# Grouped attention: exchanging partition rows by DMA copies or by matmuls with a permutation

## The chip, the cores and the metric

The kernel is one program on one core of a Trainium2 chip. The metric is the device time of one execution in microseconds; several executions are timed and the median is given. Beside them one execution is recorded by the hardware profiler, and the rows in this document are read from that record. TensorE (PE in the rows) does matmuls and loads its weights (PEld), VectorE is DVE, ScalarE is ACT, GpSimd is POOL, and SyncE (SP) here only issues DMAs.

## The reference

Two transformer blocks of two layers each run over 512 tokens of width 1024, all in float32. The change lies in the first block, in the attention branch of its mixer. Cut to that branch, each layer computes:

```python
h = rms_norm(x, norm_mix[l])
z = h @ w_in[l]                       # 2560 columns, split into ten parts
q_a = rms_norm(q_a.reshape(B, L, 8, 64), q_norm[l])
k_a = rms_norm(k_a.reshape(B, L, 2, 64), k_norm[l])
q_a = apply_axial_rope(q_a, row_cs, col_cs)
k_a = apply_axial_rope(k_a, row_cs, col_cs)
o_att = block_attention(q_a, k_a, v_a)   # 8 query heads, 2 key/value heads
...                                      # hgrn recurrence, conformer convolution
x = x + mix @ w_out[l]
x = x + square(relu(h @ w_mlp_in[l])) @ w_mlp_out[l]

def _rotate(x, cos, sin):                # on each half (32) of a head
    x1, x2 = x[..., :half], x[..., half:]     # 16 and 16
    return concatenate([x1 * c - x2 * s, x1 * s + x2 * c])
```

## The kernel before

Activations lie with features on the 128 partitions and the 512 tokens along the free dimension. A product of float32 precision is made of three matmuls on operands split into a high and a low part (w_hi, w_lo; H_hi, H_lo). Weights come in units of up to 1 MB: SP loads a unit into one of four raw slots (L2793) as soon as the unit four places earlier is done (L2783), ScalarE makes w_hi (L416), VectorE makes w_lo (L425), and TensorE multiplies (L447). `z_units` are the eight units of w_in behind the first two; each has two tiles of eight steps of three matmuls, and after each step `pe_unit` calls `weave`, so that there are 128 points.

`mixer_at` writes by hand which small step of the attention and of the convolution is placed at which point. TensorE, ScalarE and VectorE each go through the same list in order and do their part of a step, so that a wait in one step holds all that stands behind it on that engine. The steps around the change are:

- sum, root: squares of the heads are summed, and the reciprocal roots land in qk_rstd.
- spread i (L1081, L1222, L1224): TensorE spreads the factors of tile i over the partitions into bank 5; VectorE scales the tile into ROT and multiplies by the cosine table into ROT_COS. Tile 4 is the keys, tiles 0 to 3 are the queries (two heads each). The spreading waits until the scaling before it is done, since there is one bank 5.
- swap i (L1088, L1228, L1230): TensorE multiplies ROT by a fixed permutation, which exchanges neighbouring groups of 16 rows, into bank 6; VectorE multiplies by the signed sine table and adds the cosine part. It counts in qk_done.
- flip (L1088, L1234): the same with a permutation that exchanges the two halves of 64 rows of the rotated keys; VectorE copies bank 6 into k_flipped, since a query head on the lower 64 partitions needs its key head there too.
- vturn (L1095): TensorE transposes the values into bank 6, ScalarE copies them out.
- scores, turn, values, divide (L866, L877, L887; L928, L930, L902): attention by pairs of heads and blocks of 128 queries, from point 38 on. The first scores wait for all rotations.
- gated, tap (L1240, L1250): the convolution, 62 taps on VectorE, from point 36 on.

A second stream of small loads lies beside this: with most units SP also loads a quarter of a w_mod tile (L521, four DMAs of 128 KB) for the second block; GpSimd reduces it (L526 to L538) and TensorE sums it (L553) two units later. SP issues these in order between the units' weights.

Of the kernel before, what the change touches and what calls it, by code (L numbers as in the profile page):

```python
# [14 lines left out]
P = 128  # L15
# [4 lines left out]
DEPTH = 2  # L20
EPS = 1e-6
ALU = mybir.AluOpType
# [6 lines left out]
HEAD = 64  # L29
# [15 lines left out]
SLOTS, AHEAD, ACC_BANKS = 4, 2, 4  # L45
# [157 lines left out]
def build(nc, io):  # L203
    ctx = ExitStack()
    with ctx:
# [17 lines left out]
        Z = at("Z", y_at, [P, 20, L])  # L223
# [13 lines left out]
        COS = small("rope_cos", [P, L])  # L237
# [32 lines left out]
        def line(name):  # L270
            return Line(ctx.enter_context(nc.semaphore(name)))
# [114 lines left out]
        scaled, part_hi, plain = line("normalised"), line("rhs_hi_ready"), line("z_ready")  # L386
        relu_r, square_r, silu_r, mid_used = line("relu_ready"), line("square_ready"), line("silu_ready"), line("mid_used")
# [600 lines left out]
        def sync_all(who, name):  # L988
# [5 lines left out]
            else:  # L994
# [16 lines left out]
        ROT, ROT_COS, ROT_SIN = (Z[:, i, :] for i in (8, 9, 10))  # L1011
        QSTD, QRSTD = small("qk_std", [P, 40]), small("qk_rstd", [P, 40])
        CSTD, CCOL = small("conv_std", [P, NB]), small("conv_cols", [P, 2 * NB])
        (qk_sq, qk_sums, qk_std, qk_rstd, qk_spread, qk_scaled, qk_swapped, qk_done, conv_gate, conv_in, conv_part, conv_sums, conv_col,
         conv_spread, conv_less, conv_sq, conv_std, conv_rstd, conv_scaled, conv_out) = (line(n) for n in (
             "qk_squares_ready", "qk_sums_ready", "qk_std_ready", "qk_rstd_ready", "qk_rstd_spread", "qk_scaled", "qk_halves_swapped",
# [7 lines left out]
        def z_units(l):  # L1024
            return list(lin[("z", l)]) + list(lin[("zv", l)])
# [7 lines left out]
        def mixer_at():  # L1033
# [7 lines left out]
            for p, step in ((16, ("spread", 4)), (18, ("swap", 4)), (20, ("spread", 0)), (21, ("flip", 0)), (23, ("swap", 0)), (25, ("spread", 1)),  # L1041
                            (27, ("swap", 1)), (29, ("spread", 2)), (31, ("swap", 2)), (33, ("spread", 3)), (35, ("swap", 3))):
                put(p, step)
# [23 lines left out]
        def mixer_pe_step(pe, l, items, step):  # L1067
# [144 lines left out]
        def mixer_dve_step(dve, l, items, step):  # L1212
# [6 lines left out]
            elif kind == "spread":  # L1219
                dve.eng.wait_ge(qk_spread.sem, qk_spread.next(dve))  # L1220
                g = colp("q_norm", l) if i < 4 else colp("k_norm", l)
                ve.scalar_tensor_tensor(ROT, Z[:, i, :], g, banks[5][:], ALU.mult, ALU.mult).then_inc(qk_scaled.sem, qk_scaled.add())  # L1222
                dve.eng.wait_ge(qk_scaled.sem, qk_scaled.made)
                ve.tensor_tensor(ROT_COS, ROT, COS[:], ALU.mult).then_inc(dve.step.sem, dve.step.add())  # L1224
                dve.eng.wait_ge(dve.step.sem, dve.step.made)
            elif kind == "swap":
                dve.eng.wait_ge(qk_swapped.sem, qk_swapped.next(dve))
                ve.tensor_tensor(ROT_SIN, banks[6][:], SIN[:], ALU.mult).then_inc(dve.step.sem, dve.step.add())  # L1228
                dve.eng.wait_ge(dve.step.sem, dve.step.made)
                ve.tensor_tensor(Z[:, i, :], ROT_COS, ROT_SIN, ALU.add).then_inc(qk_done.sem, qk_done.add())  # L1230
                dve.eng.wait_ge(qk_done.sem, qk_done.made)
# [1535 lines left out]
        def _(eng):  # L2767
            sp = Lane(eng, "sp", None)
            prologue_sp(sp)
            for u, unit in enumerate(units):  # L2770
# [15 lines left out]
                for c, src, *k0 in unit["pieces"]:  # L2786
# [111 lines left out]
```

## Time and profile before

| | |
|---|---|
| median of 3 runs | 3816.25 us (3813.84 to 3819.67) |
| span of the profiled execution | 3819.2 us |
| TensorE busy | 3654.5 us, 96% |
| VectorE busy | 2094.7 us, 55% |
| ScalarE busy | 1377.0 us, 36% |
| GpSimd busy | 867.3 us, 23% |
| mean granted TensorE clock | 0.974 of full speed |
| DMA traffic | 377.75 MB, mean 99 GB/s |

Matmuls are pipelined: the duration of one row is longer than its distance to the next, so the pace of TensorE is read from start times. A bracket at the end of a row is the idle time ahead of it and the instruction that ended it. Where several instructions of one kind follow one another they stand in one row with their count, and the duration is that of all.

### The profile page before, as it was taken

The page shows a single profiled execution, that of the slowest core. Times are in us where ns is not written, and L with a number is a line of the kernel's source. Part 1 is how long each engine was busy: PE and PEld are TensorE (multiplying, and loading weights), DVE is VectorE, ACT ScalarE, POOL GpSimd, SP SyncE. Part 2 cuts the span into 40 slices and gives each one's busy share as a digit, 9 for nine tenths or more (in the row PEclk, how much of TensorE's full clock was granted, in tenths as well). Part 3 has the DMA queues.
Part 4 walks back from the last instruction along what each step waited for, and adds up shares of the span by engine and source line. Part 5 has one row for each costly group of instructions (what it writes and reads, how often), then busy time and mean ns, then how long its engine had stood idle before and what let it go on. Part 6 is the DMA issues. An engine that isn't in the chain of part 4 may idle for free.

```text
span 3819.2 us, 47920 instructions
## 1 busy us (share of the span) xinstructions
PE 3654.5 (96%) x19016; PEld 2946.7 (77%) x19016; DVE 2094.7 (55%) x2735; ACT 1377.0 (36%) x1839; POOL 867.3 (23%) x716
## 2 busy tenths in 40 slices
PE   8988999998899999999899999999989999989998
PEld 6667888766788878886677888788868778778887
DVE  5867443487744454456666435633564655665334
ACT  4764332276433232123663222322233334332222
POOL 2211655321065536552223620000000000000000
PEclk8999999999999999998999999999999999999999
DMA  5212555431265546663234643233322222222331
GB/s 148 78 40 71 149 147 139 100 78 42 68 151 146 137 115 160 145 144 74 52 77 102 162 118 94 77 101 98 99 71 79 72 65 85 63 65 80 101 95 67
DMA packets 564249, 377.75 MB, mean 99 GB/s; under 512 B 37297, under 2 KB 561162, under 8 KB 564026
## 3 DMA queue, kind: packets, MB, share of 16 engines
q1 hardware_dynamic: 564026, 374.69, 37.1%
q8 instruction: 151, 2.47, 0.3%
q14 instruction: 72, 0.59, 0.1%
HBM read 372.45 MB, written 2.17 MB: 98 GB/s over the span
## 4 chain that ended last, share of the span: by engine, by line
PE 79%; DVE 14%; ACT 4%; issue 3%; SPq 0%; DMA 0%; DVEq 0%; ACTq 0%
PE bank L447 62%; PE bank L455 3%; DVE conv_sum L1250 2%; PE bank L493 2%; DVE w_lo L425 2%; PE bank L866 1%; PE bank L487 1%; PE bank L488 1%; DVE norm_tmp L1709 1%; DVE std L928 1%; PE bank L2347 1%; ACT w_hi L416 1%; DVE norm_tmp L1703 1%; DVE X L1705 1%; DVE H_lo L1715 1%
## 5 line engine op out<-in xcount | busy, mean ns | idle before, releaser
L447 PE MATMUL bank<-H_hi,w_hi 128*128 128x512 f32 x2384 | 968.3, 406 | 5.0 <-DVE w_lo L425 1.8
L447 PE MATMUL bank<-H_hi,w_lo 128*128 128x512 f32 x2384 | 932.4, 391 | 0.0
L447 PE MATMUL bank<-H_lo,w_hi 128*128 128x512 f32 x2384 | 931.6, 391 | 0.0
L425 DVE TENSOR_TENSOR w_lo<-w_raw,w_hi 128x2048 fp32r<-128x2048 f32 (+3 forms) x285 | 657.1, 2306 | 148.4 <-ACT w_hi L416 140.7
L416 ACT ACTIVATE w_hi<-w_raw 128x2048 fp32r<-128x2048 f32 (+3 forms) x285 | 529.1, 1857 | 306.4 <-DMA w_raw<-in_ffn_w_up 131.3
L447 PEld LDWEIGHTS bank<-H_hi,w_hi 128*128 128x128 f32 x2384 | 448.3, 188 | 140.6 <-issue 49.0
L526 POOL TENSOR_TENSOR w_mod_raw<-w_mod_raw,silu_c 128x1024 f32<-128x1024 f32 x144 | 283.8, 1971 | 1185.7 <-DMA w_mod_raw<-in_w_mod 1139.6
L447 PE MATMUL bank<-U_hi,w_hi 128*128 128x512 f32 x1376 | 539.4, 392 | 3.7 <-DVE note L985 3.7
L447 PE MATMUL bank<-U_hi,w_lo 128*128 128x512 f32 x1376 | 535.8, 389 | 0.0
L447 PE MATMUL bank<-U_lo,w_hi 128*128 128x512 f32 x1376 | 535.6, 389 | 0.0
L447 PEld LDWEIGHTS bank<-H_hi,w_lo 128*128 128x128 f32 x2384 | 448.1, 188 | 96.7 <-issue 0.3
L447 PEld LDWEIGHTS bank<-H_lo,w_hi 128*128 128x128 f32 x2384 | 449.0, 188 | 90.8 <-issue 7.0
L1846 DVE TENSOR_TENSOR U_hi<-silu_gate,bank 128x512 fp32r<-128x512 f32 x88 | 60.5, 687 | 509.3 <-PE bank L447 499.5
L1833 ACT ACTIVATE silu_gate<-bank 128x512 f32<-128x512 f32 x88 | 52.6, 597 | 705.1 <-PE bank L447 700.8
L447 PEld LDWEIGHTS bank<-U_hi,w_hi 128*128 128x128 f32 x1376 | 258.4, 188 | 57.9 <-issue 4.2
L447 PEld LDWEIGHTS bank<-U_hi,w_lo 128*128 128x128 f32 x1376 | 258.3, 188 | 53.9
L447 PEld LDWEIGHTS bank<-U_lo,w_hi 128*128 128x128 f32 x1376 | 258.5, 188 | 52.3
L528 POOL TENSOR_TENSOR w_mod_raw<-w_mod_raw 128x512 f32<-128x512 f32 x144 | 211.3, 1467 | 11.3
L530 POOL TENSOR_TENSOR w_mod_raw<-w_mod_raw 128x256 f32<-128x256 f32 x144 | 158.3, 1099 | 11.3
L487 PE MATMUL bank<-H_hi,w_hi 128*128 128x512 f32 x320 | 135.5, 424 | 22.1 <-ACT H_hi L1681 12.1
L825 ACT ACTIVATE mid<-bank 128x512 f32<-128x512 f32 x64 | 38.3, 598 | 299.8 <-PE bank L447 278.5
L783 DVE TENSOR_TENSOR X<-X,bank 128x512 f32<-128x512 f32 x64 | 44.0, 687 | 172.3 <-PE bank L447 171.7
(368 smaller groups left out, 4681.1 us busy)
## 6 DMA issues: line engine op xcount, KB each, us to landing
w_mod_raw<-in_w_mod SPq DMA_DIRECT2D x576, 128.0 KB, 5.7
w_raw<-in_ffn_w_gate SPq DMA_DIRECT2D x88, 512.0 KB, 4.0
w_raw<-in_ffn_w_up SPq DMA_DIRECT2D x88, 512.0 KB, 5.5
w_raw<-in_dil_w_in SPq DMA_DIRECT2D x36, 1024.0 KB, 5.1
w_raw<-in_w_mlp_in SPq DMA_DIRECT2D x32, 1024.0 KB, 6.0
w_raw<-in_w_mlp_out SPq DMA_DIRECT2D x32, 1024.0 KB, 5.5
w_raw<-in_ffn_w_down SPq DMA_DIRECT2D x32, 1024.0 KB, 5.0
w_raw<-in_w_in SPq DMA_DIRECT2D x16, 1024.0 KB, 5.5
```

The source lines that it names most:

```text
L416: act.eng.activation(WH[u % SLOTS][:, 0:n], RAW[u % SLOTS][:, 0:n], ACT.Copy).then_inc(hi_done.sem, hi_done.add())
L425: dve.eng.tensor_tensor(WL[u % SLOTS][:, 0:n], RAW[u % SLOTS][:, 0:n], WH[u % SLOTS][:, 0:n].bitcast(F32), ALU.subtract).then_inc(lo_done. ...
L447: mm = pe.eng.matmul(bank[0:m, :], w[:, k, c0:c0 + m], r[:, k, :], start=(k == 0 and i == 0), stop=(k == kt - 1 and i == 2))
L455: mm = pe.eng.matmul(bank[:, jb * m:(jb + 1) * m], r[:, k, b * P:(b + 1) * P], w[:, k, c0:c0 + m], start=(k == 0 and i == 0), stop=(k == k ...
L487: pe.eng.matmul(banks[place][0:m, :], wh[:, k], rh[:, k, :], start=(k == 0), stop=False)
L493: mm = pe.eng.matmul(banks[place][0:m, :], w[:, k], r[:, k, :], start=(k == 0 and i == 0 and not halves), stop=(k == kt - 1 and w is wh an ...
L526: pool.eng.tensor_tensor(w[:], w[:], CSIL[:, 8 * part:8 * part + 8].unsqueeze(2).to_broadcast([P, DT, P]), ALU.mult).then_inc(pool.step.se ...
L528: pool.eng.tensor_tensor(w[:, 0:4], w[:, 0:4], w[:, 4:8], ALU.add).then_inc(pool.step.sem, pool.step.add())
L530: pool.eng.tensor_tensor(w[:, 0:2], w[:, 0:2], w[:, 2:4], ALU.add).then_inc(pool.step.sem, pool.step.add())
L1250: ins = ve.scalar_tensor_tensor(CONV[t][:, c0:c1], Z[:, ZA + t, c0 + s:c1 + s], w, CONV[t][:, c0:c1], ALU.mult, ALU.add)
L1833: act.eng.activation(SG[u % 2][:], bank[:], ACT.Silu).then_inc(free.sem, free.add())
L1846: dve.eng.tensor_tensor(UH[:, t, :], SG[u % 2][:], bank[:], ALU.mult).then_inc(dve.step.sem, dve.step.add())
```

## The change

The five swaps and the flip of each layer become DMA copies from SBUF to SBUF that SP issues (`sp_rotation`): eight copies of 16 rows by 512 columns for a swap, two of 64 rows for the flip. SP does this behind the weights of the unit `z_units(l)[0] + SLOTS`, and ahead of that unit's w_mod loads. It waits for each tile's scaling, issues its eight copies, and, behind the second tile's, waits for the rotated keys and issues the flip straight from Z into k_flipped. ROT, its exchanged copy and ROT_COS exist twice and are used in turn; each of the two has its own semaphore. VectorE waits for all eight copies and reads the exchanged rows from SBUF in place of bank 6. It has no copy into k_flipped any more. In the list of points the spreads move forward (16, 18, 22, 25, 29 in place of 16, 20, 25, 29, 33) and each swap stands behind the next tile's spread (20, 23, 26, 30, 34). TensorE does nothing at a swap. The turning of the values no longer waits for the rotations; the first scores wait for five rotations and for the two flip copies. Three semaphores that nothing used are no longer declared.

```diff
-        ROT, ROT_COS, ROT_SIN = (Z[:, i, :] for i in (8, 9, 10))
+        ROTS = [[Z[:, i, :] for i in three] for three in ((8, 10, 9), (6, 11, 7))]
+        ROT_SIN = Z[:, 12, :]
+        ROT_ORDER = (4, 0, 1, 2, 3)
+        halves_swapped, flipped = [line(f"qk_halves_landed{i}") for i in range(2)], line("keys_flipped")
+
+        def sp_rotation(sp, l):
+            for n, i in enumerate(ROT_ORDER):
+                rot, swapped, _ = ROTS[n % 2]
+                sp.eng.wait_ge(qk_scaled.sem, 5 * l + n + 1)
+                for r in range(0, P, 16):
+                    sp.eng.dma_start(swapped[r:r + 16, :], rot[r ^ 16:(r ^ 16) + 16, :]).then_inc(halves_swapped[n % 2].sem, halves_swapped[n % 2].add(16))
+                if n == 1:
+                    sp.eng.wait_ge(qk_done.sem, 5 * l + 1)
+                    for r in (0, HEAD):
+                        sp.eng.dma_start(KSW[r:r + HEAD, :], Z[HEAD - r:2 * HEAD - r, ZK, :]).then_inc(flipped.sem, flipped.add(16))
...
-            for p, step in ((16, ("spread", 4)), (18, ("swap", 4)), (20, ("spread", 0)), (21, ("flip", 0)), (23, ("swap", 0)), (25, ("spread", 1)),
-                            (27, ("swap", 1)), (29, ("spread", 2)), (31, ("swap", 2)), (33, ("spread", 3)), (35, ("swap", 3))):
+            for p, step in ((16, ("spread", 4)), (18, ("spread", 0)), (20, ("swap", 4)), (22, ("spread", 1)), (23, ("swap", 0)), (25, ("spread", 2)),
+                            (26, ("swap", 1)), (29, ("spread", 3)), (30, ("swap", 2)), (34, ("swap", 3))):
...
-            elif kind in ("swap", "flip"):
-                if kind == "swap":
-                    pe.eng.wait_ge(qk_scaled.sem, qk_scaled.next(pe))
-                pe.eng.wait_ge(qk_done.sem, qk_swapped.made)
-                te.matmul(banks[6][:], SWAP if kind == "swap" else FLIP, ROT if kind == "swap" else Z[:, ZK, :], start=True, stop=True).then_inc(
-                    qk_swapped.sem, qk_swapped.add())
+            elif kind == "swap":
+                return
             elif kind == "vturn":
-                pe.eng.wait_ge(qk_done.sem, 6 * (l + 1))
...
-                    pe.eng.wait_ge(qk_done.sem, 6 * (l + 1))
+                    pe.eng.wait_ge(qk_done.sem, 5 * (l + 1))
+                    pe.eng.wait_ge(flipped.sem, 32 * (l + 1))
...
             elif kind == "swap":
-                dve.eng.wait_ge(qk_swapped.sem, qk_swapped.next(dve))
-                ve.tensor_tensor(ROT_SIN, banks[6][:], SIN[:], ALU.mult).then_inc(dve.step.sem, dve.step.add())
+                _, swapped, rot_cos = ROTS[ROT_ORDER.index(i) % 2]
+                dve.eng.wait_ge(halves_swapped[ROT_ORDER.index(i) % 2].sem, halves_swapped[ROT_ORDER.index(i) % 2].next(dve, 16 * 8))
+                ve.tensor_tensor(ROT_SIN, swapped, SIN[:], ALU.mult).then_inc(dve.step.sem, dve.step.add())
...
-            elif kind == "flip":
-                dve.eng.wait_ge(qk_swapped.sem, qk_swapped.next(dve))
-                ve.tensor_copy(KSW[:], banks[6][:]).then_inc(qk_done.sem, qk_done.add())
...
+                for l in range(DEPTH):
+                    if u == z_units(l)[0] + SLOTS:
+                        sp_rotation(sp, l)
                 if u in mod_at:
                     sp_mod(sp, mod_at[u])
```

## Rows read from the trace of the kernel before

**Rows 1.** Page, part 4: the chain that ended last, by engine.

```profile
PE 79%; DVE 14%; ACT 4%; issue 3%; SPq 0%; DMA 0%; DVEq 0%; ACTq 0%
```

**Rows 2.** TensorE in time order, layer 0; start us, us, engine line operation.

```profile
72.05 1.09 PE L1081 MATMUL bank<-fixed,qk_rstd 128*64 128x128 f32 x16
...
74.57 1.02 PE L1088 MATMUL bank<-Z,fixed 128*128 128x512 f32 x2
...
75.66 0.40 PE L447 MATMUL bank<-H_lo,w_hi 128*128 128x512 f32 x1
75.89 0.40 PE L447 MATMUL bank<-H_hi,w_lo 128*128 128x512 f32 x1
...
76.91 1.09 PE L1081 MATMUL bank<-fixed,qk_rstd 128*64 128x128 f32 x16
...
82.97 1.76 PE L1088 MATMUL bank<-Z,fixed 128*128 128x512 f32 x2 [1.84 <-DVE k_flipped L1234]
...
87.00 1.09 PE L1081 MATMUL bank<-fixed,qk_rstd 128*64 128x128 f32 x16
...
101.92 0.63 PE L1095 MATMUL bank<-fixed,Z 128*128 128x128 f32 x4 [0.96 <-DVE Z L1230]
...
103.87 0.69 PE L866 MATMUL bank<-Z 64*128 64x512 f32 x1
```

**Rows 3.** TensorE in time order, layer 1, same columns.

```profile
745.10 1.09 PE L1081 MATMUL bank<-fixed,qk_rstd 128*64 128x128 f32 x16
...
755.28 1.10 PE L1088 MATMUL bank<-Z,fixed 128*128 128x512 f32 x2 [1.11 <-DVE k_flipped L1234]
...
772.62 0.63 PE L1095 MATMUL bank<-fixed,Z 128*128 128x128 f32 x4 [0.97 <-DVE Z L1230]
...
774.57 0.69 PE L866 MATMUL bank<-Z 64*128 64x512 f32 x1
```

**Rows 4.** Busy us by stretch: length, PE, PEld, DVE, ACT, POOL, clock, DMA, GB/s.

```profile
80.00:90.00 10.00, 8.16 (x38) 5.19 (x37) 5.57 (x7) 0.60 (x1) 4.31 (x4) 0.83 0.00 0
...
110.00:120.00 10.00, 9.08 (x55) 6.41 (x56) 9.47 (x12) 6.39 (x14) 0.00 (x0) 1.00 0.01 2
```

**Rows 5.** VectorE by line; duration min/median/max in ns, then first and last start.

```profile
L1224 DVE TENSOR_TENSOR Z<-Z,rope_cos x10: 691/693/1752, 74.0 to 769.4; 128x512 f32<-128x512 f32 x10
...
L1228 DVE TENSOR_TENSOR Z<-bank,rope_sin x10: 690/691/692, 75.7 to 771.1; 128x512 f32<-128x512 f32 x10
```

**Rows 6.** VectorE in time order, both layers; columns as in TensorE's.

```profile
73.26 0.75 DVE L1222 SCALAR_TENSOR_TENSOR Z<-Z,param_cols,bank 128x512 f32<-128x512 f32 x1 [2.48 <-PE bank L1081]
...
77.23 2.29 DVE L425 TENSOR_TENSOR w_lo<-w_raw,w_hi 128x2048 fp32r<-128x2048 f32 x1
...
746.31 0.75 DVE L1222 SCALAR_TENSOR_TENSOR Z<-Z,param_cols,bank 128x512 f32<-128x512 f32 x1 [4.01 <-PE bank L1081]
...
750.20 2.70 DVE L425 TENSOR_TENSOR w_lo<-w_raw,w_hi 128x2048 fp32r<-128x2048 f32 x1
```

**Rows 7.** SP's DMA issues in time order; the duration is the issuing of all.

```profile
5.43 0.43 SPq L2639 DMA_DIRECT2D param_rows<-in_norm_mix  x1
...
9.02 0.25 SPq L2639 DMA_DIRECT2D param_rows<-in_conv_ln_g  x1
...
59.44 3.73 SPq L521 DMA_DIRECT2D w_mod_raw<-in_w_mod  x4
...
71.90 2.06 SPq L521 DMA_DIRECT2D w_mod_raw<-in_w_mod  x4
```

**Rows 8.** DMA issues by kind: count, KB each, median us from issue to landing.

```profile
w_mod_raw<-in_w_mod SPq DMA_DIRECT2D x576, 128.0 KB, 5.7
...
bias_onehot<-in_onehot SPq DMA_DIRECT2D x1, 144.0 KB, 2.9
...
fixed<-in_fixed SPq DMA_DIRECT2D x1, 64.0 KB, 1.9
```

**Rows 9.** ScalarE in time order, layer 0, the split of a later unit.

```profile
120.83 1.92 ACT L416 ACTIVATE w_hi<-w_raw 128x2048 fp32r<-128x2048 f32 x1
```

More of the change, by code:

```diff
@@ L385, in build @@
             "sums_ready", "std_ready", "rstd_ready", "rstd_spread", "rstd_spread_used"))
-        scaled, part_hi, plain = line("normalised"), line("rhs_hi_ready"), line("z_ready")
-        relu_r, square_r, silu_r, mid_used = line("relu_ready"), line("square_ready"), line("silu_ready"), line("mid_used")
+        scaled, part_hi = line("normalised"), line("rhs_hi_ready")
+        square_r, silu_r, mid_used = line("square_ready"), line("silu_ready"), line("mid_used")
         s_ready, nmax_ready, p_ready, pn_ready, t_ready, pt_ready, pv_ready, o_used = (line(n) for n in (
@@ L1010, in build @@
         HEAD_SQ = [Z[:, i, :] for i in (18, 19, 12, 13, 11)]
-        ROT, ROT_COS, ROT_SIN = (Z[:, i, :] for i in (8, 9, 10))
+        ROTS = [[Z[:, i, :] for i in three] for three in ((8, 10, 9), (6, 11, 7))]
[12 more added lines that the diff above has]
+                        sp.eng.dma_start(KSW[r:r + HEAD, :], Z[HEAD - r:2 * HEAD - r, ZK, :]).then_inc(flipped.sem, flipped.add(16))
         QSTD, QRSTD = small("qk_std", [P, 40]), small("qk_rstd", [P, 40])
         CSTD, CCOL = small("conv_std", [P, NB]), small("conv_cols", [P, 2 * NB])
-        (qk_sq, qk_sums, qk_std, qk_rstd, qk_spread, qk_scaled, qk_swapped, qk_done, conv_gate, conv_in, conv_part, conv_sums, conv_col,
+        (qk_sq, qk_sums, qk_std, qk_rstd, qk_spread, qk_scaled, qk_done, conv_gate, conv_in, conv_part, conv_sums, conv_col,
          conv_spread, conv_less, conv_sq, conv_std, conv_rstd, conv_scaled, conv_out) = (line(n) for n in (
-             "qk_squares_ready", "qk_sums_ready", "qk_std_ready", "qk_rstd_ready", "qk_rstd_spread", "qk_scaled", "qk_halves_swapped",
+             "qk_squares_ready", "qk_sums_ready", "qk_std_ready", "qk_rstd_ready", "qk_rstd_spread", "qk_scaled",
              "qk_rotated", "conv_gate_ready", "conv_in_ready", "conv_taps_done", "conv_sums_ready", "conv_mean_ready", "conv_spread",
@@ L1221, in mixer_dve_step @@
                 g = colp("q_norm", l) if i < 4 else colp("k_norm", l)
-                ve.scalar_tensor_tensor(ROT, Z[:, i, :], g, banks[5][:], ALU.mult, ALU.mult).then_inc(qk_scaled.sem, qk_scaled.add())
+                rot, _, rot_cos = ROTS[ROT_ORDER.index(i) % 2]
+                ve.scalar_tensor_tensor(rot, Z[:, i, :], g, banks[5][:], ALU.mult, ALU.mult).then_inc(qk_scaled.sem, qk_scaled.add())
                 dve.eng.wait_ge(qk_scaled.sem, qk_scaled.made)
-                ve.tensor_tensor(ROT_COS, ROT, COS[:], ALU.mult).then_inc(dve.step.sem, dve.step.add())
+                ve.tensor_tensor(rot_cos, rot, COS[:], ALU.mult).then_inc(dve.step.sem, dve.step.add())
                 dve.eng.wait_ge(dve.step.sem, dve.step.made)
             elif kind == "swap":
-                dve.eng.wait_ge(qk_swapped.sem, qk_swapped.next(dve))
-                ve.tensor_tensor(ROT_SIN, banks[6][:], SIN[:], ALU.mult).then_inc(dve.step.sem, dve.step.add())
+                _, swapped, rot_cos = ROTS[ROT_ORDER.index(i) % 2]
+                dve.eng.wait_ge(halves_swapped[ROT_ORDER.index(i) % 2].sem, halves_swapped[ROT_ORDER.index(i) % 2].next(dve, 16 * 8))
+                ve.tensor_tensor(ROT_SIN, swapped, SIN[:], ALU.mult).then_inc(dve.step.sem, dve.step.add())
                 dve.eng.wait_ge(dve.step.sem, dve.step.made)
-                ve.tensor_tensor(Z[:, i, :], ROT_COS, ROT_SIN, ALU.add).then_inc(qk_done.sem, qk_done.add())
-                dve.eng.wait_ge(qk_done.sem, qk_done.made)
-            elif kind == "flip":
-                dve.eng.wait_ge(qk_swapped.sem, qk_swapped.next(dve))
-                ve.tensor_copy(KSW[:], banks[6][:]).then_inc(qk_done.sem, qk_done.add())
+                ve.tensor_tensor(Z[:, i, :], rot_cos, ROT_SIN, ALU.add).then_inc(qk_done.sem, qk_done.add())
                 dve.eng.wait_ge(qk_done.sem, qk_done.made)
```

## The prediction, made before the changed kernel was built

> **What bounds the kernel now.** I read the chain of waits first: TensorE carries 79% of the chain that ended last, so the kernel ends when TensorE has got through its list [rows 1]. A matmul that is taken out, or a wait of TensorE that goes, therefore shortens the kernel wherever nothing else comes due. The change touches one stretch in each of the two layers: from the first spreading of the norm factors (L1081, step spread 4, woven in at point 16) to the first scores of the grouped attention (L866). I read that stretch next in TensorE's instructions in order of time: it runs from 72.05 to 103.87 in layer 0, 31.82 us [rows 2], and from 745.10 to 774.57 in layer 1, 29.47 us [rows 3]. Last I read what follows it: VectorE is busy for 9.47 us of ten and TensorE for 9.08 [rows 4]. There the two run in step, and VectorE's chain hangs on the same first scores, so whatever the scores gain both engines gain.
>
> **Removed from TensorE.** Each layer has six exchanges (five swaps, one flip; L1088). The first begins at 74.57; the second ordinary matmul behind it begins at 75.66, and ordinary ones follow each other by 0.23 us, so an exchange costs 1.09 - 0.23 = 0.86 us [rows 2], and six cost 5.2 us a layer. With them go the waits that they brought: in layer 0 1.84 us ahead of the swap at 82.97 (bank 6 was still to be copied to k_flipped) and 0.96 us ahead of the turning of the values at 101.92, whose wait for the rotation the change drops [rows 2]. Behind the longer wait TensorE ran slower: from that swap to the next spreading it took 4.03 us, where the same work took 2.34 us from 74.57 to 76.91, so 1.69 us more [rows 2]; the granted clock over 80 to 90 is 0.83, so part of it ran at 1.2 GHz in place of 2.4 [rows 4]. Sum for layer 0: 5.2 + 1.84 + 0.96 + 1.69 = 9.7 us. In layer 1 the waits are 1.11 and 0.97 us with no such slow stretch [rows 3]: 5.2 + 2.1 = 7.3 us. If nothing else came due, the first scores would start at 94.2 and 767.3, and the two layers would give 17.0 us.
>
> **Added: copies behind SP's queue.** Each exchange of rows is now eight copies of 16 rows (32 KB), issued one after another by SP, then VectorE waits for all eight. No row of the trace shows a copy from SBUF to SBUF, so I bound it. Issue: the 8 KB load of 16 rows took SP 0.43 us; four loads of 128 KB took 2.06 us (0.52 each), my upper end; a 2 KB load took 0.25, 0.29 to the next start, my lower end [rows 7]. I take 0.40 from one start to the next, nearest to the load of 16 rows. Landing: 1.9 us for a 64 KB load, 2.9 for one of 144 KB [rows 8]; I take 2.0, since these copies are smaller still. From the scaled tile to its exchanged rows in place (T below) this makes 7 x 0.40 + 2.0 = 4.8 us, with ends of 7 x 0.29 + 1.9 = 3.9 and 7 x 0.52 + 2.9 = 6.5.
>
> The Trainium skill speaks against such copies: "DMA: Bandwidth & Descriptors", section "Rules for kernel authors", says that small transfers under 64 KB are nearly all overhead and should be made one large one, and its table on sequencer cost gives 512 cycles per plain DMA instruction for earlier generations, an estimate of 0.43 us at 1.2 GHz. By that figure T would be 5.0 us in place of 4.8 and the first scores some 0.6 us later a layer; the 0.43 us row agrees.
>
> **The new chain, step by step (layer 0).** VectorE's steps are 0.78 us for the scaling (0.75 with its gap), 0.72 for the cosine product and 1.44 for the sine product and addition, 2.33 for a w_lo split [rows 5, 6]. TensorE's spreads now start 2.6, 4.0, 3.3 and 4.0 us apart (a spreading adds 1.22 us, a point of three matmuls 0.69): 74.65, 78.6, 81.9, 85.9, each usable by VectorE 1.2 us later. Spread n+2 must also wait for scaling n+1, since they share bank 5.
> - Keys scaled at 74.01 [rows 6]; rows in place at 78.8; but VectorE still has query tile 0 (76.6, cosine 77.4) and the w_lo split (79.7) ahead of it, so they hide the whole copy. Keys rotated at 81.1. SP issued tile 0's copies from 77.2, in place at 82.0, then two flips to 81.9.
> - Tile 1 scaled at 81.9, tile 0 rotated 84.05, tile 2 scaled 84.8, cosine 85.55. Tile 1's rows come at 81.9 + 4.8 = 86.7: VectorE waits 1.1 us, rotated 88.15.
> - Tile 3 scaled at 88.9, cosine 89.65; tile 2's copies, issued from 85.1, come at 89.9, rotated 91.35. Tile 3's rows come at 88.9 + 4.8 = 93.7, rotated 95.15.
>
> So the first scores start at 95.3, not at TensorE's own 94.2: 1.1 us of new wait, 103.87 - 95.3 = 8.6 us gained. The chain to remember is three copies deep: scaled keys, T, tile 1, T, tile 3, T. In layer 1 the scaling of the keys ends at 747.06 and the split takes 2.70 us, not 2.29 [rows 6], so its scores come at 747.06 + 21.3 + 0.4 = 768.8: 5.8 us gained. Together 14.4 us. VectorE also loses the copy into k_flipped, 0.69 us; that sits in a stretch where it waits, so I count nothing.
>
> **What is moved on SP.** The w_mod loads of that unit and the weights of the unit after it now queue behind the rotation. SP is held to about 92.1, then issues 2.06 us of w_mod loads [rows 7], then the weights at some 94.2. ScalarE takes those weights (its w_hi pass at 120.83 [rows 9]) some 112 in the new time; even a landing of 5.7 us leaves over 10 us, so nothing. GpSimd's work on the delayed w_mod tile moves from about 80 into the stretch where VectorE is full. A VectorE operation with both operands in SBUF took 1.75 us at most against 0.69 [rows 5] when GpSimd ran beside it: between 0 and 1.06 us a layer, I take 0.5, so 1.0 us in all. The waits that are dropped, the second set of buffers and the semaphores that are no longer declared cost nothing.
>
> **Sum.** 14.4 - 1.0 = 13.4 us. The profiled span is 3819.2 us, 2.95 above the median of 3816.25 and inside the spread of its runs (3813.84 to 3819.67); the difference carries over as it is: 3816.25 - 13.4 = 3802.9 us.
>
> **Rivals.**
> - *TensorE's own pace.* With T at 3.9 us tile 3 is rotated at 93.3, ahead of TensorE at 94.2. Gain 17.0 less 0 to 1: 3799 to 3800. For it: the copies are small and never leave the core. Against: three T in a row leave little cover after tile 1.
> - *Slow copies eat the gain.* With T at 6.5 us (0.52 and 2.9) the same walk gives: keys rotated 82.0, tile 1's rows 89.9, tile 3's rows 98.7, first scores 100.3. That is 3.6 us of gain in layer 0 and 1.1 in layer 1, and TensorE then stands for several us; if it then runs slow as after 82.97, 1.7 us more are lost a layer. Gain less GpSimd's 1.0: between 0.3 and 3.7 us, so 3812.5 to 3816. For it: SP's in-order queue, with 42 issues a layer.
> - *Slower: copies land like the w_mod loads.* Those took 5.7 us from issue to landing [rows 8]. If the rotation's copies did so on every tile, T = 2.8 + 5.7 = 8.5 and the chain becomes 3 x 8.5 + 5.9 + 0.15 = 31.6 us behind the scaled keys: scores at 105.6 and 778.6, later than now by 1.7 and 4.1 us, with slow stretches (2 x 1.7) and GpSimd's 1.0 about 10 us in all, 3826. It decides from T of about 7. A full queue would act likewise: four loads took 3.73 us at 59.44, where other loads lay close ahead [rows 7]. Against: only one 1 MB load lies ahead of the first tile and nothing ahead of the others.
> - *The change does not reach the bound.* If attention and convolution behind the stretch were paced by something that doesn't start with the first scores, the gain would be given back there. VectorE's 9.47 [rows 4] speaks for a tight stretch, but its work starts with the same release. Same as now, 3816.
>
> **Chances.** Forecast (3800.5 to 3808.5, T from 4.1 to 5.6) 0.50; TensorE's pace 0.18; slow copies 0.16; given back behind the stretch 0.04; slower 0.12. A measurement of this kernel can tell about 0.2% from no change, 7.6 us. So faster is 0.50 + 0.18 = 0.68, same 0.16 + 0.04 = 0.20, slower 0.12. The range leaves out the slower case and runs from 3797 (TensorE's pace with 2 us of the runs' scatter) to 3816.
>
> **What the new profile would show.** Right: no matmul from L1088; 21 to 22 us from the scaled keys to the first scores; SP's copies some 0.4 us apart; VectorE waiting about 1 us for tile 1's rows and 2 us for tile 3's, little for the others; TensorE waiting about 1 us at the first scores, not at the spreads. Wrong: a T of 6 or more, which shows as waits of TensorE at the spreads (bank 5) and several us at the scores; or the first scores early by 8 us, and the output projection of the layer not.

## The result and the profile after

The changed kernel takes 3827.3 us (median of 20 runs, 3821.24 to 3835.0), the kernel before, run beside it, 3817.99 us (20 runs, 3805.16 to 3829.87). The ratio is 1.0029 with a 95% interval of 1.0021 to 1.0037: slower. The medians differ by 9.3 us, and the ratio stands for 11 us (8 to 14 us by its interval). The forecast was 3802.9 us in a range of 3797 to 3816, so sign and size are both wrong. The profiled execution has a span of 3823.2 us against 3819.2 before.

The page of after, parts 1 and 4 (the latter answers to [rows 1]):

```profile
span 3823.2 us, 47940 instructions
...
PE 3645.4 (95%) x18992; PEld 2944.8 (77%) x18992; DVE 2093.8 (55%) x2733; ACT 1377.0 (36%) x1839; POOL 867.0 (23%) x716
...
PE 78%; DVE 13%; ACT 4%; issue 3%; SPq 2%; DMA 0%; DVEq 0%; ACTq 0%
```

TensorE is busy 9.1 us less than before, and yet the end came later. What is new is SP's queue, with 2% of the chain. Its issues in order of time, layer 0 (answers to [rows 7]; start, us for all issues of the row, engine, line, count):

```profile
71.61 0.39 SPq L2802 DMA_DIRECT2D w_raw<-in_w_in  x1
74.17 10.57 SPq L1022 DMA_DIRECT2D Z<-Z  x16
84.78 1.23 SPq L1026 DMA_DIRECT2D k_flipped<-Z  x2
86.06 15.73 SPq L1022 DMA_DIRECT2D Z<-Z  x24
101.83 2.06 SPq L521 DMA_DIRECT2D w_mod_raw<-in_w_mod  x4
```

SP issues the 42 copies of the layer one behind the other from 74.17 to 101.79: 27.6 us, with a single pause of 0.4 us in them. The copies' own line (durations of one issue, min/median/max in ns, then from issue to landing; answers to [rows 8]):

```profile
L1022 SPq DMA_DIRECT2D Z<-Z x80: 515/589/1171, 74.2 to 776.4; - x80
...
  DVE Z L1241: 25.8, 10
...
DMA to landing us min/median/max: 1.9/1.9/2.7
```

A copy lands in 1.9 us. What is slow is the issue, 0.59 us, and 15.73 / 24 = 0.655 us from one start to the next on average (most lie 0.63 us apart, and one issue of that row took the 1.17 us). VectorE waits for all ten tiles of the two layers, 25.8 us in all. Its instructions in layer 0, in order of time (answers to [rows 6]):

```profile
73.39 0.75 DVE L1234 SCALAR_TENSOR_TENSOR Z<-Z,param_cols,bank 128x512 f32<-128x512 f32 x1 [2.48 <-PE bank L1096]
...
80.70 0.69 DVE L1241 TENSOR_TENSOR Z<-Z,rope_sin 128x512 f32<-128x512 f32 x1 [0.90 <-DMA Z<-Z]
...
82.15 0.75 DVE L1234 SCALAR_TENSOR_TENSOR Z<-Z,param_cols,bank 128x512 f32<-128x512 f32 x1
...
86.22 0.69 DVE L1241 TENSOR_TENSOR Z<-Z,rope_sin 128x512 f32<-128x512 f32 x1 [2.60 <-DMA Z<-Z]
...
93.11 0.69 DVE L1241 TENSOR_TENSOR Z<-Z,rope_sin 128x512 f32<-128x512 f32 x1 [3.96 <-DMA Z<-Z]
...
98.17 0.69 DVE L1241 TENSOR_TENSOR Z<-Z,rope_sin 128x512 f32<-128x512 f32 x1 [2.13 <-DMA Z<-Z]
...
103.23 0.69 DVE L1241 TENSOR_TENSOR Z<-Z,rope_sin 128x512 f32<-128x512 f32 x1 [3.64 <-DMA Z<-Z]
103.96 0.69 DVE L1243 TENSOR_TENSOR Z<-Z 128x512 f32<-128x512 f32 x1
104.68 0.69 DVE L1249 TENSOR_TENSOR Z<-Z 128x512 f32<-128x512 f32 x1
```

From tile to tile the rows come 5.1 to 5.5 us apart, which is eight issues, with 6.9 us where the two flips lie between. A tile's copies also stand in the queue behind those of the tile before: tile 1 is scaled at 82.15 + 0.75 = 82.90, and its rows are there at 93.11, 10.2 us later. TensorE beside it, both layers (answers to [rows 2, 3]):

```profile
83.05 1.09 PE L1096 MATMUL bank<-fixed,qk_rstd 128*64 128x128 f32 x16 [0.93 <-DVE Z L1234]
...
88.57 1.09 PE L1096 MATMUL bank<-fixed,qk_rstd 128*64 128x128 f32 x16 [1.47 <-DVE Z L1234]
...
104.70 1.22 PE L866 MATMUL bank<-Z 64*128 64x512 f32 x1 [8.22 <-DVE Z L1243]
...
779.92 1.22 PE L866 MATMUL bank<-Z 64*128 64x512 f32 x1 [7.73 <-DVE Z L1243]
```

TensorE was through with its own work at 104.70 - 8.22 = 96.5 and then stood. The first scores come 32.52 us behind the first spreading (which starts at 72.18) in layer 0 and 32.09 us in layer 1 (747.83). Before it was 31.82 and 29.47 [rows 2, 3]. That is 3.3 us later in all, a third of the loss.

The other two thirds are seen on VectorE. Here is VectorE of the kernel before at the same place:

```profile
101.81 0.69 DVE L1240 TENSOR_TENSOR Z<-Z 128x512 f32<-128x512 f32 x1
102.54 0.55 DVE L1248 TENSOR_SCALAR conv_sum<-Z,param_cols 128x512 f32<-128x512 f32 x1
105.14 1.23 DVE L928 TENSOR_REDUCE std<-bank 128x2 f32<-128x1024 f32 x1 [2.05 <-PE bank L866]
```

Before, VectorE began the convolution (L1240) ahead of the first scores and then waited 2.05 us for them. It was early, since behind the last swap TensorE had the turning of the values and more to do. After, its last rotation is what releases the scores, so it begins the convolution with them: 32.50 and 32.07 us behind the first spreading against 29.76 and 27.41, that is 7.4 us later over two layers. Behind that point VectorE is nearly full, as the stretch from the first convolution step to the eighth reduction of scores shows, kernel before first, then after (length; busy us of PE, PEld, DVE, ACT, POOL; granted clock; DMA share; GB/s):

```profile
101.81:156.29 54.48, 50.39 (x297) 33.34 (x297) 48.38 (x60) 37.57 (x64) 17.26 (x15) 1.00 0.22 59
```

```profile
104.68:160.75 56.07, 53.26 (x286) 34.65 (x287) 51.89 (x59) 36.97 (x63) 25.12 (x19) 0.88 0.35 88
...
110.00:120.00 10.00, 8.62 (x27) 5.60 (x28) 9.65 (x9) 6.09 (x13) 9.53 (x7) 0.61 0.15 25
```

That stretch is 1.6 us longer in layer 0 and 0.9 in layer 1 (55.66 against 54.78): 2.5 us more. In layer 0 the delayed w_mod tiles keep GpSimd busy 25.12 us instead of 17.26, and VectorE's own work, 59 instructions in both, takes 51.89 us instead of 48.38. The extra time lies on instructions that run beside one of GpSimd's: these take 9.1 us more than the shortest of their kind, before 5.7, the others 0.4 and before 0.3 us. VectorE makes up 2.0 us of it by waiting less. Together 7.4 + 2.5 = 9.9 us, and the eighth scores are indeed 4.4 and 5.6 us later, 10.0 together, about the 9 to 11 us that were measured. Single traces differ by some us further on, so the stretches up to the eighth scores are compared from traces, and the total from medians.

### The profile page after: what moved, and what is told of

Its sections match the earlier page's. It is cut to its first block, busy times and chain, and to the rows that moved or that the text cites. A ratio compares the mean times of both kernels' runs of the same rounds, so it can differ in the third digit from the quotient of the medians.

```text
span 3823.2 us, 47940 instructions
## 1 busy us (share of the span) xinstructions
PE 3645.4 (95%) x18992; PEld 2944.8 (77%) x18992; DVE 2093.8 (55%) x2733; ACT 1377.0 (36%) x1839; POOL 867.0 (23%) x716
## 4 chain that ended last, share of the span: by engine, by line
PE 78%; DVE 13%; ACT 4%; issue 3%; SPq 2%; DMA 0%; DVEq 0%; ACTq 0%
PE bank L447 61%; PE bank L455 3%; DVE conv_sum L1259 2%; PE bank L493 2%; DVE w_lo L425 2%; PE bank L866 1%; SPq L1022 1%; PE bank L487 1%; PE bank L488 1%; DVE norm_tmp L1718 1%; DVE std L928 1%; ACT w_hi L416 1%; PE bank L2356 1%; DVE norm_tmp L1712 1%; DVE X L1714 1%
## 5 line engine op out<-in xcount | busy, mean ns | idle before, releaser
L487 PE MATMUL bank<-H_hi,w_hi 128*128 128x512 f32 x320 | 136.3, 426 | 22.1 <-ACT H_hi L1690 12.1
```

The costliest lines, as they stand in the source:

```text
L487: pe.eng.matmul(banks[place][0:m, :], wh[:, k], rh[:, k, :], start=(k == 0), stop=False)
```

## The experiments

Theory: the eight issues a tile on SP's one queue set the pace, and the loss is what reaches VectorE at the convolution. Rivals: the landing of the copies or their traffic; the w_mod loads pushed behind the copies; TensorE's slow clock behind its 8 us wait; the new order of the steps. All ratios are to the kernel before, run beside it on the same chip (its medians lie between 3815.72 and 3818.85). An interval holds some 4 to 5 us to each side. In the diffs the counts of the semaphores are left out.

### One copy a tile

```diff
-for r in range(0, P, 16):
-    sp.eng.dma_start(swapped[r:r + 16, :], rot[r ^ 16:(r ^ 16) + 16, :])
+sp.eng.dma_start(swapped, rot)
```

> The changed kernel with one copy of 128 rows per tile in place of eight of 16 (it copies each row to its own partition, so the exchange is left out). Issue theory: SP needs about 0.65 us for each copy whatever its size, and the copy lands 2 us after its issue; the exchanged rows are then there 2.0 to 2.5 us after the scaling, SP has 7 issues a layer in place of 42, and the first scores start at TensorE's own pace, 22 us after the first spreading (32.5 in the changed kernel). Ratio to before 0.995 to 0.997. Landing theory (the path between two tiles in SBUF is slow for the bytes): 256 KB land no sooner than before, ratio 1.00 to 1.003.

This kernel leaves the exchange out: each row goes to its own partition. Measured 3799.12 us, ratio 0.9958 (0.9946 to 0.9971). First scores at +21.8 and +22.6 us behind the first spreading. The copies' line and TensorE's first scores:

```profile
L1021 SPq DMA_DIRECT2D Z<-Z x10: 465/476/601, 74.8 to 753.3; - x10
...
  DVE Z L1240: 0.5, 2
...
DMA to landing us min/median/max: 2.2/2.4/4.8
```

```profile
94.58 0.69 PE L866 MATMUL bank<-Z 64*128 64x512 f32 x1
```

The same bytes land about as late, 2.4 us, yet VectorE waits 0.5 us for them in all instead of 25.8, and TensorE no longer stands at its scores (no bracket). The number of issues is the cause, not the bytes or the landing. That the rows no longer cross partitions does not explain it: an issue of 32 rows without the crossing takes the same 0.59 us as one of 16 rows with it (next section). It is also a ceiling for this idea, 16 us, which the exchange of 16-row groups cannot reach, since it needs more than one copy.

### Four copies, sixteen copies

```diff
-for r in range(0, P, 16):
-    sp.eng.dma_start(swapped[r:r + 16, :], rot[r ^ 16:(r ^ 16) + 16, :])
+for r in range(0, P, 32):    # four: each row to its own partition, no exchange
+    sp.eng.dma_start(swapped[r:r + 32, :], rot[r:r + 32, :])
...
+for r in range(0, P, 8):     # sixteen, in another run: the exchange is kept
+    sp.eng.dma_start(swapped[r:r + 8, :], rot[r ^ 16:(r ^ 16) + 8, :])
```

> The changed kernel with four copies of 32 rows per tile in place of eight of 16 (each row to its own partition, the exchange is left out). Issue theory: 3 x 0.65 + 2.0 = 4.0 us from the scaling to the rows, first scores 22 to 23 us after the first spreading, ratio 0.995 to 0.998. Landing theory: as the changed kernel, 1.003.

> The changed kernel with sixteen copies of 8 rows per tile in place of eight of 16, same bytes and same rows. Issue theory: 82 issues a layer at 0.65 us take 53 us of SP where 42 took 27.6, all of it on the path to the first scores: 26 us a layer, 52 in all, ratio 1.016 to 1.018 (a little more if TensorE runs at 1.2 GHz behind the wait). Landing theory (time goes with bytes or with the path): no change, 1.003.

Four: 3811.36 us, 0.9975 (0.9966 to 0.9985), scores at +23.8 and +22.2. Sixteen: 3879.72 us, 1.0160 (1.0146 to 1.0174), scores at +60.1 and +60.0.

```profile
L1022 SPq DMA_DIRECT2D Z<-Z x40: 507/590/1973, 75.0 to 757.3; - x40
...
  DVE Z L1241: 6.8, 4
```

```profile
L1022 SPq DMA_DIRECT2D Z<-Z x160: 624/624/1072, 73.2 to 831.1; - x160
...
  DVE Z L1241: 81.4, 10
```

An issue costs the same for 16 and 32 rows, 0.59 us, and 0.62 for 8. With four copies SP needs 4 x 0.65 = 2.6 us a tile and stands between tiles, and VectorE waits for four of the ten, 6.8 us; with eight SP needs 5.2 us; with sixteen VectorE waits 81.4 us. Eight lies just past the point where the queue takes over.

### Two queues

```diff
-for r in range(0, P, 16):        # SP
+for r in range(0, HEAD, 16):     # SP; ScalarE issues range(HEAD, P, 16) at the step spread
```

> The changed kernel with four of the eight copies of each tile issued by SP and four by ScalarE, each queue in its own order. Issue theory with a price for each queue alone: 3 x 0.65 + 2.0 = 4.0 us from the scaling to the rows, first scores 22 to 24 us after the first spreading, ratio 0.995 to 0.998. If what is slow is shared by both queues (making of the descriptors, or the engines), the rows still come after 6.5 us or more and the ratio stays at 1.003.

3813.09 us, 0.9985 (0.9974 to 0.9995), a little short of the 0.995 to 0.998 that was expected, scores at +23.6 and +22.4.

```profile
74.79 11.86 ACTq L1162 DMA_DIRECT2D Z<-Z  x12
```

```profile
96.31 0.69 PE L866 MATMUL bank<-Z 64*128 64x512 f32 x1 [1.49 <-DVE Z L1249]
...
104.40 1.22 PE L866 MATMUL bank<-Z 64*128 64x512 f32 x1 [5.38 <-ACT gqa_probs L902]
```

The full exchange, some 17 us ahead of after by the two ratios: two queues issue side by side. The first scores come as early as with four copies (15.3 us ahead of before, both layers), but 9.9 us of that are gone by the eighth, where four copies lose 6.7. ScalarE is now held by its issues (0.61 us each), and the second scores wait 5.38 us for probabilities that ScalarE makes.

### Flip by copies, swaps by matmuls

```diff
 (before)
-(21, ("flip", 0)),
...
+sp.eng.wait_ge(qk_done.sem, 5 * l + 1)
+for r in (0, HEAD): sp.eng.dma_start(KSW[r:r + HEAD, :], Z[HEAD - r:2 * HEAD - r, ZK, :])
```

> The kernel before with the flip alone made a DMA copy (two copies of 64 rows from the rotated keys into k_flipped), the swaps still matmuls in the old order; turning the values waits for the five rotations since it shares bank 6. Issue theory: two issues of 0.6 us that nobody waits for; a matmul exchange of 0.86 us a layer, the VectorE copy of 0.69 and the waits of 1.84 and 1.11 us ahead of the next swap go, with the slow stretch behind one of them: 4 to 8 us in all, ratio 0.998 to 0.999. If it is the presence of copies in SP's order as such that costs (w_mod loads and GpSimd's work displaced), no gain: 1.000 to 1.001.

> The kernel before with the flip as two DMA copies, the swaps still matmuls, and two sets of rotation buffers with each swap behind the next tile's spread. Issue theory: nobody waits for a copy; TensorE does 22.2 us of its own between the first spreading and the first scores plus five exchanges of 0.86, about 26.5 to 27.5, against 27.65 with the flip alone; ratio 0.998 to 0.999. If the new order in itself delays the scores (VectorE behind), it is slower than the flip alone.

The flip alone: 3812.70 us, 0.9988 (0.9980 to 0.9997). With two sets of rotation buffers and each swap placed behind the next spreading as well: 3815.45 us, 0.9987 (0.9978 to 0.9997).

```profile
76.75 1.16 SPq L1017 DMA_DIRECT2D k_flipped<-Z  x2
```

```profile
99.20 0.69 PE L866 MATMUL bank<-Z 64*128 64x512 f32 x1
```

This part of the change gains on its own, since two issues of 0.58 us replace a matmul and the wait of 1.84 us for bank 6 [rows 2]. Scores at +27.7 and +27.9. The new order brings the scores 1.4 us further forward in all (+27.1 twice), but not beyond what a median can tell.

### w_mod loads first

```diff
+if u in mod_at: sp_mod(sp, mod_at[u])
 if u == z_units(l)[0] + SLOTS: sp_rotation(sp, l)
-if u in mod_at: sp_mod(sp, mod_at[u])
```

> The changed kernel with SP issuing the w_mod loads of that unit ahead of the rotation's copies, as in the kernel before, and not behind them. Issue theory: the rotation starts some 0 to 0.5 us later at most, since the w_mod issues are over before the keys are scaled; the first scores come as in the changed kernel; ratio 1.002 to 1.003. Rival (displaced w_mod loads): the loss behind the first scores, 3.9 us between the first and the fourth scores of layer 0, comes from GpSimd working on two w_mod tiles back to back beside a full VectorE; it goes, and the ratio falls to 1.000 to 1.001.

3830.45 us, 1.0031 (1.0021 to 1.0041), the same as after. The rotation starts as before: its first copy is issued 2.1 us behind the first spreading, in the kernel after 2.0. GpSimd's work in the stretch falls from 25.12 to 19.79 us, but the stretch stays:

```profile
106.13:162.55 56.42, 52.80 (x287) 33.96 (x287) 51.15 (x59) 36.96 (x63) 19.79 (x15) 0.91 0.30 77
```

So the w_mod loads queued behind the copies are not what costs.

### The table in HBM as source

```diff
-sp.eng.dma_start(swapped[r:r + 16, :], rot[r ^ 16:(r ^ 16) + 16, :])
+sp.eng.dma_start(swapped[r:r + 16, :], io["rope"][1][r ^ 16:(r ^ 16) + 16, :])
```

> The changed kernel with the eight copies of each tile reading 16 rows of the sine table in HBM in place of the scaled tile in SBUF (so the exchange is replaced by other data). If an issue is dear because both sides are in SBUF, it falls to the 0.43 us of the load of 16 rows: 42 issues at about 0.48 take 20 us, first scores some 26 us after the first spreading, ratio 0.999 to 1.000. If it is dear for another reason (the slice of 16 rows, many in a row), it stays at 0.59 to 0.65 and the ratio at 1.003.

This kernel puts rows of a table in place of the exchanged rows. 3813.36 us, 0.9991 (0.9982 to 1.0001), scores at +26.1 and +26.0.

```profile
L1022 SPq DMA_DIRECT2D Z<-in_rope x80: 314/420/1429, 74.9 to 766.4; - x80
...
DMA to landing us min/median/max: 1.8/1.8/3.2
```

```profile
83.74 12.17 SPq L1022 DMA_DIRECT2D Z<-in_rope  x24
```

Eight copies of the same size whose source is in HBM are issued 12.17 / 24 = 0.51 us apart instead of 0.655. So the price of an issue hangs on where the source lies, and in this chain the difference is worth some 14 us of the kernel (1.0029 against 0.9991). It is also why the row of a 16-row load in [rows 7] misled.

### Filling TensorE's wait

```diff
 if (kind, i) == ("scores", 0):
+    pe.eng.wait_ge(qk_scaled.sem, 5 * (l + 1))
+    u = z_units(l)[2]
+    for _ in range(30):
+        te.matmul(banks[5][:], WH[u % SLOTS][:, 0:P], H[0][:, 0, :], start=True, stop=True)
     pe.eng.wait_ge(qk_done.sem, 5 * (l + 1))
```

> The changed kernel with 30 added matmuls of 128x512 on TensorE (their result is overwritten) ahead of its wait at the first scores, once the fifth tile is scaled: about 7 of the 8 us in which TensorE stands are filled. Clock theory: the wait itself is only part of the loss; the rest is TensorE at 1.2 GHz behind it, 3.5 us between the first and the fourth scores of each layer (22.1 and 21.8 us against 18.3 and 18.9 in the kernel before). With the filling the granted clock stays near 1 there, the stretch takes 18.5 to 20 us, and the ratio falls from 1.003 to about 1.001 to 1.002 although TensorE does more work. Rival (the stretch is longer because VectorE and ScalarE begin it unprepared, or because GpSimd runs beside them): it stays at 21 to 22 us and the ratio at 1.003 or above.

> The changed kernel with both edits that did nothing alone: w_mod loads ahead of the rotation (one w_mod tile less for GpSimd behind the first scores) and 30 added matmuls ahead of the wait (clock kept up). VectorE took 56.1 and 55.7 us from its first convolution step to the eighth scores in the changed kernel, against 54.5 and 54.8 before. If two limits lie side by side there (VectorE slowed beside GpSimd, TensorE at 1.2 GHz), the stretch falls to 54 to 55 us only now, by 1.5 to 2 us a layer against each edit alone (56.4 and 56.5 with w_mod first), and the ratio to 1.002 to 1.0035. If it stays at 56, something else makes it longer.

The fill alone: 3832.49 us, 1.0042 (1.0030 to 1.0054); with the w_mod loads first too: 3826.41 us, 1.0029 (1.0018 to 1.0041). First the kernel after around its first scores, then the filled one over the same time:

```profile
105.00:110.00 5.00, 4.64 (x10) 2.02 (x8) 3.85 (x5) 0.26 (x1) 2.19 (x2) 0.50 1.09 286
```

```profile
100.00:105.00 5.00, 5.00 (x24) 3.91 (x24) 2.33 (x4) 0.00 (x0) 0.00 (x0) 1.00 0.56 135
105.00:110.00 5.00, 2.52 (x12) 1.16 (x10) 4.13 (x4) 1.64 (x5) 3.55 (x3) 0.97 1.13 283
```

The clock part was as forecast: with nothing to do for 8 us TensorE is granted 0.50 behind it (1.2 GHz), with the fill 0.97 (2.4 GHz), and from the first to the fourth scores it takes 19.3 and 20.2 us instead of 22.1 and 21.8. The time was not: by the eighth scores the two kernels are level (+84.4 and +84.9 against +85.2 and +84.2). The filled kernel starts its scores 0.7 us later in each layer, and from VectorE's first convolution step to the eighth reduction it takes 55.4 and 55.7 us, the kernel after 56.1 and 55.7. So the slow clock, which lay beside a nearly full VectorE, cost at most 0.7 us in layer 0 and nothing that shows in layer 1. With the w_mod loads first as well the stretch is 55.4 and 55.6 us, where 54 to 55 was expected, no shorter than with the fill alone. That the filled kernel's ratio is even above after's (1.0042 against 1.0029, intervals that overlap) has no explanation that I tested.

### Two tiles by copies, three by matmuls

```diff
-(16 spread 4) (18 spread 0) (20 swap 4) (22 spread 1) (23 swap 0) ...
+SWAPPED = {4: Z[:, 10, :], 1: Z[:, 13, :]}   # keys and tile 1 by copies, the others in bank 6
+(16 spread 4) (18 spread 0) (20 swap 0) (21 swap 4) (22 spread 1) (24 spread 2)
+(26 swap 2) (28 spread 3) (30 swap 1) (32 swap 3)
```

> The flip and the swaps of the keys and of query tile 1 as DMA copies, the other three swaps as matmuls, each copied tile used two or more steps of VectorE later than its copies are issued. Issue theory: 18 issues a layer take SP 12 us, a tile's rows are there 6.5 us after its scaling, and VectorE has other work for most of that; TensorE has three exchanges of 0.86 us: first scores about 25 us after the first spreading (27.1 with five matmuls), ratio 0.997 to 0.998. If copies cost in another way than by their wait in turn (slower VectorE or TensorE beside them), it is no faster than with five matmuls, 0.9987.

3811.58 us, 0.9989 (0.9977 to 1.0001), where more was expected. Scores at +25.7 and +26.4, 3.5 us ahead of the flip alone over both layers. VectorE reached the convolution early, but there:

```profile
96.67 2.21 DVE L1260 TENSOR_TENSOR Z<-Z 128x512 f32<-128x512 f32 x1 [1.62 <-ACT Z L1180]
98.92 1.39 DVE L1268 TENSOR_SCALAR conv_sum<-Z,param_cols 128x512 f32<-128x512 f32 x1
```

It first waits for ScalarE, whose gate was due no earlier, and then its two operations take 2.21 and 1.39 us for 0.69 and 0.55, while GpSimd works on a w_mod tile (its first two operations on it run from 96.44 to 98.34 and from 98.42 to 100.02). Of 9.2 us by which the first scores are early, 3.1 are left at the eighth.

### Late tiles

```diff
+(13, 18, 19) as a third set of buffers, ROTS[n % 3]
-(22 spread 1) (23 swap 0) (25 spread 2) (26 swap 1) (29 spread 3) (30 swap 2) (34 swap 3)
+(22 spread 1) (25 spread 2) (26 swap 0) (29 spread 3) (30 swap 1) (39 swap 2) (43 swap 3)
 if (kind, i) == ("scores", 0):
-    pe.eng.wait_ge(qk_done.sem, 5 * (l + 1))
+    pe.eng.wait_ge(qk_done.sem, 5 * l + 2)        # keys and tile 0; all of them at scores 2
...
+if n > 2: sp.eng.wait_ge(qk_done.sem, 5 * l + n - 1)    # in sp_rotation, ahead of the copies
```

> The changed kernel with its copies as they are (eight of 16 rows, 42 issues a layer, all on SP), but a third set of buffers, the swaps of tiles 2 and 3 at points 39 and 43, behind the first steps of the convolution, and the first scores waiting for the keys and tile 0 alone; the scores of pair 2 wait for all five. VectorE theory: what counts is not the first scores but when VectorE comes to the convolution, since it has 48 us of work in the 54 us up to the eighth scores; it came to it 7.4 us later in the changed kernel (both layers), and waited 13 us a layer for copies. Here it comes to it at 22 to 24 us after the first spreading (32.5 in the changed kernel, 21.4 with one copy a tile), and the ratio is 0.996 to 0.9975 although SP issues as much as before. Rival (SP's 27 us of issuing are the cost wherever their result is awaited, or the copies disturb the other loads): 1.001 to 1.003.

3816.63 us, 1.0004 (0.9993 to 1.0015): 9.5 us ahead of after by the two ratios, but far from the forecast. The first scores come at +22.6 and +23.3, and VectorE is at the convolution at +22.7 and +22.8, as forecast. TensorE, then VectorE, layer 0:

```profile
94.99 0.69 PE L866 MATMUL bank<-Z 64*128 64x512 f32 x1
...
111.43 1.22 PE L866 MATMUL bank<-Z 64*128 64x512 f32 x1 [6.19 <-DVE Z L1248]
```

```profile
107.32 2.38 DVE L1246 TENSOR_TENSOR Z<-Z,rope_sin 128x512 f32<-128x512 f32 x1
109.74 1.64 DVE L1248 TENSOR_TENSOR Z<-Z 128x512 f32<-128x512 f32 x1
```

The copies of tiles 1 to 3 no longer hold the first scores. But the VectorE part of tiles 2 and 3 has moved out of a stretch in which VectorE had time into the one in which it is full, and beside GpSimd (107.26 to 109.15, then 109.23 to 110.82) tile 3's two operations take 4.0 us instead of 1.4. The wait comes back at the third pair of scores, 6.19 us.

### All runs beside one another

Change against the kernel before, sum of both layers, us: start of the first scores, VectorE's first convolution step and the eighth scores, each counted from the first spreading of its layer, one trace a kernel; last the measured change, (ratio - 1) x 3818.

| kernel | first scores | VectorE at the convolution | eighth scores | measured |
|---|---|---|---|---|
| after | +3.3 | +7.4 | +10.0 | +11 |
| one copy | -16.9 | -13.7 | -11.9 | -16 |
| four copies | -15.3 | -11.2 | -8.6 | -10 |
| two queues | -15.3 | -7.8 | -5.4 | -6 |
| flip alone | -5.7 | -5.7 | -6.7 | -5 |
| flip, new order | -7.1 | -7.1 | -6.2 | -5 |
| w_mod first | +4.5 | +8.6 | +11.1 | +12 |
| sixteen copies | +58.9 | +62.9 | +65.4 | +61 |
| source in HBM | -9.2 | -5.2 | -2.0 | -3 |
| fill | +4.7 | +8.1 | +10.0 | +16 |
| fill, w_mod first | +5.5 | +9.3 | +10.9 | +11 |
| two tiles by copies | -9.2 | -7.8 | -3.1 | -4 |
| late tiles | -15.3 | -11.6 | -1.5 | +2 |

The first scores, on which the prediction rested, overstate the gain in nearly every row with copies for the swaps. The eighth scores give the measured change within some 4 us except for the fill. VectorE's arrival lies between them. In kernels that leave the swaps to matmuls the first two columns agree; with copies for the swaps VectorE is 1.4 to 7.5 us later at the convolution than the scores would suggest, because it no longer has its lead.

## Why the prediction was wrong

**Removed from TensorE: right.** No row of L1088 is left, TensorE was ready for the first scores at 96.5, where 94.2 was forecast, and in layer 1 at 779.92 - 7.73 = 772.2, which is 24.4 us behind its first spreading (22.2 forecast). The 2.3 us between are its waits at the spreads, 0.93 and 1.47 us, which the forecast had at nothing and had named as the sign of a T of 6 or more.

**The issue of a copy: the step that failed.** I took 0.40 us from start to start with ends of 0.29 and 0.52. It is 0.655. The ends came from rows of loads whose source is HBM [rows 7], and for copies of 16 rows from there the range was right: 0.51. The text itself said that no row shows a copy from SBUF to SBUF, and then let the nearest rows be the interval. They were not even the dearest small loads of that trace, which has these between the rows shown:

```profile
6.44 0.51 SPq L2639 DMA_DIRECT2D param_rows<-in_norm_pre  x1
7.00 0.63 SPq L2639 DMA_DIRECT2D param_rows<-in_norm_post  x1
7.66 0.90 SPq L2639 DMA_DIRECT2D param_rows<-in_b_mod  x2
```

The two loads of 24 KB start 0.56 and 0.66 us ahead of the next one. An upper end of 0.66 would have held the measured 0.655. The landing was right, 1.9 us for 2.0. With these two T is 7 x 0.655 + 1.9 = 6.5 us; measured for the keys from 74.14 (end of the scaling) to 80.70, 6.6 us. The keys' copies find an empty queue. The query tiles' do not, and for them the same time is 9.5, 10.2, 9.7 and 7.9 us, which no walk with one T for every tile holds.

The prediction brought to this step the 512 cycles that the Trainium skill, "DMA: Bandwidth & Descriptors", gives for a plain DMA instruction on earlier generations, an estimate of 0.43 us at 1.2 GHz. The runs show 0.42 us for the duration with the source in HBM, which agrees, and 0.59 with the source in SBUF, where the measurement decides against it. The section "Rules for kernel authors" of that page of the Trainium skill advises one large transfer in place of small ones; the run with one copy agrees, with 0.48 us a tile where eight copies take 5.2.

**The form of the chain: wrong too.** I made a chain of three T (the walk itself hid the first of them) and asked how long one tile takes. I didn't add up what the queue has to do. For a T of 6.5 us the walk of "slow copies" gave first scores at 100.3; with the keys' T at 6.6 they came at 104.70. It is 42 issues; at 0.50 us they fill the 21.3 us that the forecast had from the scaled keys to the scores, and from there the queue itself is the chain, not T. At 0.655 it is 74.17 + 27.6 = 101.8, plus what is left of the last landing, 1.4, which is the 103.23 of tile 3. Only the forecast's upper end, 0.52, touched that point.

**"The two run in step, so whatever the scores gain both engines gain": wrong.** The 2.05 us for which VectorE waited at its first reduction of scores show that it came early and had a lead. The change took the lead away, for another 4.1 us over two layers beyond the 3.3 at the scores (7.4 in all). The one-copy run shows it from the other side, where the scores gain 16.9 us and VectorE 13.7.

**Moved on SP.** The w_mod loads went behind the copies as said, to 101.83 (92.1 forecast), and GpSimd's tile went with them into the full stretch. The price forecast was 0.5 us a layer. The stretch grew by 1.6 and 0.9 us, and VectorE's own work in it by 3.5 and 3.2 us, on instructions beside GpSimd's; of this it made up 2.0 and 2.4 us by waiting less. Putting the loads first did not shorten the stretch, so its growth is not shown to come from them; with the loads first and the fill it is 55.4 and 55.6 us against 54.5 and 54.8 before. Up to 1 us a layer stays without a shown cause.

**The rivals.** "Slower" was given 0.12 and was the outcome. Its place (the chain of rotations behind SP) was right, and its T of 8.5 us lies among the measured 6.6 to 10.2. Its mechanism was not: it took a landing of 5.7 us, and landings were 1.9. That its price, 10 us, comes close to the measured 9 to 11 is luck: it had 5.8 us at the first scores (measured 3.3) and 3.4 for a slow clock that cost next to nothing, and it had no term for VectorE's lead. The mechanism that holds stands in "slow copies": the in-order queue with 42 issues a layer. There its upper end of 0.52 was too low, so it ended at a small gain. TensorE's slow clock behind its wait, for which that rival counted 1.7 us a layer, is there (0.61 over 110 to 120) and cost at most 0.7 us in layer 0 and nothing that shows in layer 1, by the filled wait.

**"The change does not reach the bound": partly right**, though it had a chance of only 0.04. Where the scores came early with copies for the swaps, the traces give part of the gain back behind them: 16.9 to 11.9 us with one copy (though its median moved by 16), 15.3 to 1.5 with the late tiles.

**Left open.** What share of VectorE's longer stretch is GpSimd's, and why the filled kernel's median lies above that of after. Copies issued by GpSimd, and the two queues with only some tiles by copies, were not tried. The best kernels with the whole computation are two queues (0.9985), the reordered flip (0.9987) and the flip alone (0.9988), each some 5 us ahead of the kernel before and not to be told apart.

## What to carry to other kernels

Before small DMAs replace an engine's work, multiply the number of issues by the time from one start to the next and hold that against the whole stretch; one tile's latency says too little when a queue is served in order. Take the price of an issue from a DMA with the same kind of source and destination, and if the trace has none, let the upper bound be at least the dearest small issue in it, not the nearest row. Where two engines meet, the arrival that counts is that of the engine which is full behind the meeting point; a small wait ahead of its first instruction there is a lead, and a change can use it up.

## What was not expected of the hardware

- An issue of a copy from SBUF to SBUF held SP for 0.59 us (0.655 from start to start on average with 16 rows) with 16 or 32 rows of 2 KB and 0.48 with 128 rows; 16 rows with a source in HBM 0.42 (0.51 on average). On ScalarE's queue it was 0.61, and both queues issued at the same time.
- Behind a wait of 8.22 us TensorE was granted 0.50 of its clock (1.2 GHz) at its first scores; with matmuls in that wait, 0.97 (2.4 GHz).
- Copies in the core landed as fast as small loads: 1.9 us for 32 KB, 2.3 for 128 KB (the flip), 2.4 for 256 KB.
- VectorE operations with both operands in SBUF took 2.21 to 2.38 us instead of 0.69 beside GpSimd's products on a w_mod tile. The 1.75 us of [rows 5] is no upper bound.
